# Depthwise convolution and layer norm between two matrix products: where the last taps, the sums, the norm and two roundings are done

**Trace summary.** One profiled execution on the slowest core, in us unless ns is written; L12 is line 12 of the kernel. 1 busy time (PEld: TensorE's weight loads), 2 busy tenths in 40 slices (PEclk: granted clock), 3 DMA queues, 4 the chain that ended last, 5 costly groups with the idle time before them and its releaser, 6 DMA issues.

```text
span 1279.2 us, 15852 instructions
## 1 busy us (share of the span) xinstructions
PE 1209.5 (95%) x6203; PEld 637.8 (50%) x6203; DVE 444.4 (35%) x885; ACT 291.6 (23%) x424; POOL 287.1 (22%) x117
## 2 busy tenths in 40 slices
PE   9999999999899998999899898989998998999995
PEld 8999997787533432343243234323432432343332
DVE  3899999913423120212112121202121121102116
ACT  5655556433500300020020002000200110030001
POOL 6999998584320000000000000000000000000001
PEclk9999999999999999999999999999998999999998
DMA  9966755256999999999999999999999999999993
GB/s 291 223 181 187 198 167 214 85 194 263 407 396 430 427 427 428 428 428 428 429 429 428 429 428 428 411 430 427 427 430 429 426 427 431 428 414 423 429 413 155
DMA packets 107777, 462.86 MB, mean 362 GB/s; under 512 B 10704, under 2 KB 76240, under 8 KB 80080
## 3 DMA queue, kind: packets, MB, share of 16 engines
q1 hardware_dynamic: 107728, 462.19, 90.2%
HBM read 460.02 MB, written 2.10 MB: 361 GB/s over the span
## 4 chain that ended last, share of the span: by engine, by line
PE 68%; DMA 25%; DVE 2%; ACT 2%; issue 1%; POOL 1%; SPq 1%; DVEq 0%; ACTq 0%
PE ps L1706 27%; DMA ring<-in_wu 25%; PE ps L1399 14%; PE ps L1770 9%; PE ps L1509 6%; PE ps L1577 4%; PE ps L1606 3%; ACT conv L862 1%; PE ps L1386 1%; POOL ring_r L608 1%; PE ps L1642 1%; PE ps L1459 1%; PE ps L1701 1%; PE ps L1655 1%; DMA ring<-in_xT 1%
## 5 line engine op out<-in xcount | busy, mean ns | idle before, releaser
L1706 PE MATMUL ps<-ring,conv 128*64 128x512 f32 x2016 | 453.5, 605 | 34.9 <-DMA ring<-in_wu 30.2
L1706 PEld LDWEIGHTS ps<-ring,conv 128*64 128x64 f32 x2016 | 148.0, 139 | 332.8 <-issue 297.6
L1770 PE MATMUL ps<-ring,par 128*64 128x512 f32 x992 | 219.7, 595 | 4.6 <-DVE par L1269 4.6
L608 POOL TENSOR_TENSOR ring_r<-ring,ring_r 128x2048 fp32r<-128x2048 f32 x46 | 213.6, 4661 | 35.1 <-ACT ring_r L707 35.0
L647 POOL TENSOR_TENSOR rstd<-mv,minus_half 128x1 f32<-128x1 f32 (+1 forms) x3 | 2.9, 959 | 899.3 <-DVE mv L1338 886.7
L1263 DVE TENSOR_TENSOR u<-u,ps 128x256 f32<-128x256 f32 x32 | 13.5, 422 | 435.0 <-ACT u L872 435.0
L984 DVE SCALAR_TENSOR_TENSOR ps<-u,par,ps 128x256 f32<-128x256 f32 x400 | 158.2, 485 | 4.7 <-ACT ps L765 4.7
L1770 PEld LDWEIGHTS ps<-ring,par 128*64 128x64 f32 x992 | 68.5, 137 | 142.6 <-issue 135.3
L1399 PE MATMUL ps<-x_hi,ring_r 128*128 128x272 f32 x960 | 125.5, 288 | 0.0
L1399 PEld LDWEIGHTS ps<-x_hi,ring_r 128*128 128x128 f32 x960 | 122.0, 188 | 0.2
L1285 DVE COPY y<-ps 64x1024 f32<-64x1024 f32 x31 | 38.0, 1227 | 230.2 <-PE ps L1770 227.2
(11 more groups left out here) (211 smaller groups left out, 764.1 us busy)
## 6 DMA issues: line engine op xcount, KB each, us to landing
ring<-in_wd SPq DMA_DIRECT2D x62, 2048.0 KB, 15.7
ring<-in_wg SPq DMA_DIRECT2D x61, 2048.0 KB, 15.2
ring<-in_wu SPq DMA_DIRECT2D x60, 2048.0 KB, 19.5
ring<-in_w SPq DMA_DIRECT2D x46, 1024.0 KB, 6.0
ring<-in_wg SPq DMA_DIRECT2D x6, 1024.0 KB, 7.8
ring<-in_wu SPq DMA_DIRECT2D x6, 1024.0 KB, 9.9
ring<-in_wd SPq DMA_DIRECT2D x4, 1024.0 KB, 15.3
ring<-in_xT SPq DMA_DIRECT2D x4, 544.0 KB, 7.2
```

The source lines that it names most:

```text
L608: nc.gpsimd.tensor_tensor(ring_r[:, lo_slot(c), :], ring[:, raw_slot(c), :], ring_r[:, hi_slot(c), :].bitcast(f32), ALU.subtract).then_inc ...
L1706: mm = nc.tensor.matmul(ps_gu[hh * SLOTS:(hh + 1) * SLOTS, :].rearrange("p (a f) -> p a f", a=2), xgT[:, 4 * m + c, q, :], ring[:, pair_of ...
L1770: mm = nc.tensor.matmul(ps_y[g * SLOTS:(g + 1) * SLOTS, nb, :], midT[:, f % 2, (f // 2) * SLOTS:(f // 2 + 1) * SLOTS], ring[:, s, g * 1024 ...
```

**Starting point.**

| what | value |
|---|---|
| median of three runs | 1280.78 us |
| the three runs | 1281.89, 1280.18, 1280.78 us |
| profiled execution, span from first to last instruction | 1279.2 us |
| PE busy, share of the span | 1209.5 us, 95% |
| DVE busy | 444.4 us, 35% |
| ACT busy | 291.6 us, 23% |
| POOL busy | 287.1 us, 22% |
| chain that ended last, by engine | PE 68%, DMA 25%, DVE 2%, ACT 2%, POOL 1% |
| mean granted TensorE clock, share of full speed | 0.986 |

**Reference program.**

```python
def conformer_conv(x, pw1_w, pw1_b, dw_w, dw_b, ln_g, ln_b, pw2_w, pw2_b):
    a, gate = jnp.split(x @ pw1_w + pw1_b, 2, axis=-1)          # 2048 -> 2 x 2048
    u = a * jax.nn.sigmoid(gate)
    u = lax.conv_general_dilated(                               # 31 taps, each channel by itself
        u, dw_w[:, None, :], window_strides=(1,), padding=[(CONV_WIDTH - 1, 0)],
        dimension_numbers=('NWC', 'WIO', 'NWC'), feature_group_count=u.shape[-1]) + dw_b
    u = jax.nn.silu(layer_norm(u, ln_g, ln_b))                  # over the 2048 channels
    return u @ pw2_w + pw2_b

# in reference(), DEPTH = 1
h = layer_norm(DEEPNORM_ALPHA * h + mix, ln_mix_g[i], ln_mix_b[i])
h = layer_norm(DEEPNORM_ALPHA * h + moe_ffn(h, ...), ln_ffn_g[i], ln_ffn_b[i])
```

**Patch.**

- Of the last channel tile, DVE takes 19 taps instead of 25 and starts its two running sums itself; PE takes eight taps as products with diagonal matrices, which ACT makes beforehand from the identity; ACT begins no sums there. DVE makes `u` of the last tile after all sums of the tile before it. One more addition joins PE's part.
- The sums over channels of tiles 4 to 13 (mean) and 0 to 14 (squares) are made with 32-column matrices of ones in four groups of rows of PSUM, copied by ACT with 1/32, and folded by one more product; only the last tiles are added at the end. Two of the squarings are moved ahead of the last tile's products.
- The norm chain: ACT squares the mean from PSUM; the Newton step is two products and one combined operation on DVE, with the factor -0.5 in the scaling; the mean is copied to SBUF after the first tile is scaled, and the fifth bank's priming waits for that copy.
- At the start, ACT makes the first sigmoid and the first two running sums ahead of the rounding of chunk 3; the split of the bias `b2` comes later on ACT and on POOL.
- POOL makes the rest of chunk 35 in four pieces of 512 columns; ACT's rounding of that chunk has moved.

```diff
--- before.py
+++ after.py
@@ -56,6 +56,8 @@
 BEGUN = 2
 SUMMED = 4
 DVE_TAPS = TAPS - BEGUN - SUMMED
+LAST_PE = 8
+LAST_DVE = TAPS - SUMMED - LAST_PE
 WARM = 16
 PIECES = (4, 2)
 WARM_PIECE = 2
@@ -65,7 +67,9 @@
 TILE_OPS = DVE_TAPS + 3
 SHIFT_TILES = 4
 SHIFTED = ((0, 4),)
-SQUARED = ((4, 8), (8, 12), (12, 14), (14, 15), (0, 4), (15, 16))
+SQUARED = ((4, 8), (8, 12), (12, 14), (0, 4), (14, 15), (15, 16))
+SQUARED_FIRST = 2
+QUARTER = 32
 NORMED = ((0, 1), (1, 2), (2, 4), (4, 8), (8, 12), (12, 16))
 
 
@@ -118,7 +122,9 @@
         terms = sb("terms", [P, TERMS, SEQ])
 
         mean_sb, rstd_c, var_c, newton = (terms[:, m, :] for m in range(TERMS - 4, TERMS))
-        minus_root, total_c, shift = (terms[:, m, :] for m in range(TERMS - 7, TERMS - 4))
+        total_c, shift = (terms[:, m, :] for m in range(TERMS - 6, TERMS - 4))
+        quarter_mean, quarter_sq = terms[:, 8, :], terms[:, 9, :]
+        diag = h_lo_all[:, 0, 256:256 + LAST_PE * P].rearrange("p (m c) -> p m c", c=P)
         minus_half = sb("minus_half", [P, TT])
         ones = sb("ones", [P, P])
         mean_w = sb("mean_w", [P, P])
@@ -201,7 +207,8 @@
         gfirst = ps[:, 7, small + 2 * TT * GROUPS:small + 2 * TT * GROUPS + TT]
         best_f = ps[:, 7, small + 32:small + 32 + 2 * TT].rearrange("p (t k) -> p t k", t=TT)
 
-        ps_shift, ps_mean, ps_var = ps[:, 5, 0:SEQ], ps[:, 5, 0:SEQ], ps[:, 4, 0:SEQ]
+        ps_shift, ps_mean, ps_var = ps[:, 5, 0:SEQ], ps[:, 5, 0:SEQ], ps[:, 4, SEQ:2 * SEQ]
+        ps_quarter_mean, ps_quarter_sq, ps_taps = ps[:, 5, 0:SEQ], ps[:, 4, 0:SEQ], ps[:, 2, 0:SEQ]
 
         ps_end = ps[:, 4:6, :]
         ps_gain = ps[:, 0:3, :]
@@ -243,8 +250,10 @@
         shift_ps, shifted = sem("shift_ps"), sem("shifted")
         centred = sem("centred")
         squared = sem("squared")
+        diag_s, taps_ps = sem("diag_s"), sem("taps_ps")
+        quarters_ps, quarters_sb = sem("quarters_ps"), sem("quarters_sb")
         var_in = sem("var_in")
-        root, root_2 = sem("root"), sem("root_2")
+        mean_sq, mean_kept, root = sem("mean_sq"), sem("mean_kept"), sem("root")
         var_ready = sem("var_ready")
         root_made = sem("root_made")
         pool_steps = sem("pool_steps")
@@ -361,6 +370,10 @@
 
             return s // 4 * 4 + 3 if kind != "down" else s + 1
 
+        def conv_ready(eng, k):
+
+            eng.wait_ge(taps, k * TILE_OPS + (TILE_OPS if k < KT - 1 else LAST_DVE + 3))
+
         def n_is(n, value):
 
             return isinstance(n, int) and n == value
@@ -608,6 +621,16 @@
                 nc.gpsimd.tensor_tensor(ring_r[:, lo_slot(c), :], ring[:, raw_slot(c), :],
                                         ring_r[:, hi_slot(c), :].bitcast(f32), ALU.subtract).then_inc(w_lo, 1)
 
+            def low_parts(n, c, parts):
+
+                pool.wait_ge(w_hi, n + 1)
+                size = 2048 // parts
+                for a in range(parts):
+                    cols = slice(a * size, (a + 1) * size)
+                    ins = nc.gpsimd.tensor_tensor(ring_r[:, lo_slot(c), cols], ring[:, raw_slot(c), cols],
+                                                  ring_r[:, hi_slot(c), cols].bitcast(f32), ALU.subtract)
+                ins.then_inc(w_lo, 1)
+
             def pool_sum(tile, j):
 
                 part = products_of(j)
@@ -655,17 +678,19 @@
             for n in range(1, PARTS):
                 if n not in DVE_LOWS:
                     low(n, n)
+            low_pass(0)
             pool.wait_ge(b2_hi, 1)
             nc.gpsimd.tensor_tensor(b2_parts[:, 1, :], b2_cols[:, :], b2_parts[:, 0, :].bitcast(f32),
                                     ALU.subtract).then_inc(b2_lo, 1)
-            low_pass(0)
             with pool.Fori(1, KT // 4 - 1) as i:
                 low_pass(i)
             low_pass(KT // 4 - 1, tiles=3)
             for a, b in SHIFTED:
                 shift_tiles(a, b)
             pool_sum(KT - 1, 3)
-            for n in range(W1_CHUNKS + 2, W_CHUNKS):
+            low(W1_CHUNKS + 2, 2)
+            low_parts(W1_CHUNKS + 3, 3, 4)
+            for n in range(W1_CHUNKS + PARTS, W_CHUNKS):
                 low(n, n % 4)
 
             for t in range(TT):
@@ -718,13 +743,17 @@
                     nc.scalar.activation(by_rows(ring_r[:, hi_slot(c), :])[:, ks, :],
                                          by_rows(ring[:, raw_slot(c), :])[:, ks, :], ACT.Copy
                                          ).then_inc(w_hi if last else w_first_hi[c], 1)
-            for n in range(2, PARTS):
-                high(n, n)
-
-
-            act.wait_ge(b2_s, 16)
-            nc.scalar.activation(b2_parts[:, 0, :], b2_cols[:, :], ACT.Copy).then_inc(b2_hi, 1)
+            high(2, 2)
             act.wait_ge(par_s, 16)
+
+            def square(c):
+
+                a, b = SQUARED[c]
+                if (a, b) in SHIFTED:
+                    act.wait_ge(centred, SHIFTED.index((a, b)) + 1)
+                else:
+                    conv_ready(act, b - 1)
+                nc.scalar.activation(squares[:, a:b, :], conv[:, a:b, :], ACT.Square).then_inc(squared, 1)
 
             def gates_of(i):
                 for j in range(4):
@@ -747,7 +776,16 @@
                         high(2 * tile + PARTS, 2 * j + PARTS)
                     else:
                         high(2 * tile + PARTS, 2 * j + PARTS)
+                        if last:
+                            for m in range(LAST_PE):
+                                k = LAST_DVE + m
+                                ins = nc.scalar.activation(diag[:, m, :], ident[:, :], ACT.Copy,
+                                                           scale=par[:, at + 5 + k:at + 6 + k])
+                            ins.then_inc(diag_s, 1)
                         gate()
+                        if last:
+                            for c in range(SQUARED_FIRST):
+                                square(c)
                         if isinstance(i, int) and tile == SHIFT_TILES + 1:
                             act.wait_ge(shift_ps, 1)
                             nc.scalar.activation(shift, ps_shift, ACT.Copy, scale=KT / SHIFT_TILES).then_inc(shifted, 1)
@@ -755,7 +793,7 @@
                         high(2 * tile + 1 + PARTS, 2 * j + 1 + PARTS)
                     act.wait_ge(made, tile + 1)
                     wait(act, taps, (tile - 1) * TILE_OPS)
-                    for m in range(BEGUN):
+                    for m in range(0 if last else BEGUN):
                         k = DVE_TAPS + m
                         tap = par[:, ds(at + 5 + k, 1)]
                         if m == 0:
@@ -763,7 +801,10 @@
                                                        scale=tap, bias=par[:, ds(at + 2, 1)])
                         else:
                             ins = nc.scalar.activation(running(j)[m], u[:, j % 2, k:k + SEQ], ACT.Copy, scale=tap)
-                    ins.then_inc(begun, 1)
+                    if not last:
+                        ins.then_inc(begun, 1)
+                    if first:
+                        high(PARTS - 1, PARTS - 1)
                     for m in range(SUMMED):
                         k = DVE_TAPS + BEGUN + m
                         ins = nc.scalar.activation(products_of(j)[:, m, :], u[:, j % 2, k:k + SEQ], ACT.Copy,
@@ -783,6 +824,8 @@
                                      running((j + 3) % 4)[1], ACT.Copy).then_inc(kept, 1)
 
             gates_of(0)
+            act.wait_ge(b2_s, 16)
+            nc.scalar.activation(b2_parts[:, 0, :], b2_cols[:, :], ACT.Copy).then_inc(b2_hi, 1)
             act.wait_ge(consts, N_CONSTS)
             nc.scalar.activation(ones_r[:, :], ones[:, :], ACT.Copy).then_inc(ones_r_s, 1)
             gates_of(1)
@@ -791,21 +834,19 @@
             gates_of(KT // 4 - 1)
 
 
-            for c, (a, b) in enumerate(SQUARED):
-                if (a, b) in SHIFTED:
-                    act.wait_ge(centred, SHIFTED.index((a, b)) + 1)
-                else:
-                    act.wait_ge(taps, (b - 1) * TILE_OPS + DVE_TAPS + (3 if b < KT else 2))
-                nc.scalar.activation(squares[:, a:b, :], conv[:, a:b, :], ACT.Square).then_inc(squared, 1)
-                if c == 2:
-                    high(W1_CHUNKS + 3, 3)
-                if c == len(SQUARED) - 2:
-                    preload(ACT.Abs_reciprocal_sqrt)
+            for c in range(SQUARED_FIRST, len(SQUARED) - 1):
+                square(c)
+            act.wait_ge(quarters_ps, 1)
+            nc.scalar.activation(quarter_mean, ps_quarter_mean, ACT.Copy, scale=1.0 / QUARTER).then_inc(quarters_sb, 1)
+            high(W1_CHUNKS + 3, 3)
+            act.wait_ge(quarters_ps, 2)
+            nc.scalar.activation(quarter_sq, ps_quarter_sq, ACT.Copy, scale=1.0 / QUARTER).then_inc(quarters_sb, 1)
+            preload(ACT.Abs_reciprocal_sqrt)
+            square(len(SQUARED) - 1)
+            act.wait_ge(sums, 1)
+            nc.scalar.activation(newton, ps_mean, ACT.Square).then_inc(mean_sq, 1)
             act.wait_ge(var_in, 1)
```

(125 more changed lines are left out.)

**Forecast.** The prediction took the chain between the first and second big matrix product as the bound. Tap and norm savings, set against GpSimd turns and late priming, gave a small gain: 1280.2 us, between 1278.2 and 1282.3 us.

**Outcome.** New time over old: 1.0019, so close to no change.

| | before | after |
|---|---|---|
| median | 1280.55 us (8 runs, 1280.01 to 1281.89) | 1282.78 us (8 runs, 1281.80 to 1286.21) |
| after / before | | 1.0019, 95% interval 1.0010 to 1.0028 |
| profiled execution: its time, its span | not listed, 1279.2 us | 1282.54 us, 1280.2 us |
| TensorE busy | 1209.5 us | 1206.4 us |
| tap sum of the last tile ready | 218.25 us | 216.75 us |

The change made the kernel slower by 2.2 us; that is small, but clear of noise. The table, read from both traces, follows the loss: 1.5 us are won with the taps, all of it is gone when the SiLU starts, 0.6 us more is lost by the start of the second product, and another 1.5 us by the last rounded chunk, some 75 us into it.

A forecast was written before the change was run, and what follows sets the result against it.

The forecast's parts named there:

- the strongest way to the other side: In the norm: every step loses a turn to GpSimd and TensorE then primes late, giving 1282.0 us; slower had chance 0.08.
- The tap sum 1.8 us earlier: Last channel tile: six VectorE taps fewer save 2.4 us; one more sum costs 0.45 us, the later gated input about 0.15 us.
- The shorter norm chain, 0.7 us more: Norm behind the tap sum: without a copy and a product ahead of the variance, it could give 0.7 us more.
- Turns with GpSimd: Norm steps on VectorE beside GpSimd's remainders: each step may wait for the next of four pieces, about 1.15 us.
- full alternation: VectorE and GpSimd taking turns throughout the norm: second product starts near 225 us, without any near 222 us.
- Late priming: TensorE ahead of the second product: the last priming pair, one matrix of which takes 1.12 us, waits for the copied mean.
- The early sigmoid worth 0.2 us at most: Kernel start: the first tile starts sooner, but the second waits for a weight chunk landing at 39.5 us; 0.2 us at most.
- A shift of the second product is a shift of the end: Behind the second product: work follows TensorE and the weight stream, so its start's shift was taken as the end's shift.

**Why the prediction was wrong.**

The prediction was a small gain, 1280.2 us with 1278.2 to 1282.3 us as its range and 8% for slower by over 0.2%; the kernel became 2.2 us slower, 1282.78 us (1.0019, 1.0010 to 1.0028). What it named as the strongest way to the other side, the norm's steps losing turns to GpSimd and a late priming, at 1282.0 us, is what happened, and a fall of TensorE's clock, which it did not have, came on top.

The main cause: the last steps of the layer norm came to lie inside GpSimd's work. With nothing else changed than GpSimd's two remainders being made ahead of the norm, each whole, the kernel takes 1281.16 us (0.9997, 0.9989 to 1.0006), so the loss is gone; the three steps that make the reciprocal root then take 0.42, 0.42 and 0.43 us, against 0.51, 1.38 and 1.37 us in the changed kernel, 2.0 us less in all. By the traces these 2.0 us only took back what was won, as the SiLU starts when it did before; the loss itself lies behind it, in a priming on TensorE that waited for a copy of the mean behind the delayed steps (0.6 us) and in a slower second product after that wait (1.5 us, some 1.0 us of it by TensorE's lower clock).

- **The tap sum 1.8 us earlier.** It was 1.5 us: 216.75 us against 218.25 us. The taps began 0.33 us later than before, not 0.15 us. The mechanism was right.
- **The shorter norm chain, 0.7 us more.** Nothing of either arrived: the SiLU of the first tile starts at 222.96 us, and at 222.95 us before. With GpSimd's remainders out of the way the chain from the tap sum to the SiLU took 4.20 us, against 4.70 us before, so 0.5 us was there to win. With four taps on TensorE instead of eight the tap sum is ready 1.6 us later and the SiLU starts only 0.5 us later (both counted from the start of the last tile's sigmoid); the time is the same within noise (1283.38 us). GpSimd's end set most of the pace, not the taps. No kernel took back the shorter chain or the folded sums alone.
- **Turns with GpSimd.** This is the step that failed: the term was sized too small. The prediction knew both ends, a second product near 225 us with full alternation and near 222 us without, and took a value between them as the likeliest; it started at 224.56 us. The trace before had shown a VectorE operation with two SBUF operands take 5.53 us behind a whole GpSimd operation; that was the evidence for the first end, and no row spoke for the other. The Trainium skill's page "SBUF — State Buffer", section "Who interferes with whom", says that such an operation contends with a GpSimd operation that reads SBUF, and that the shared ports are held for a whole instruction while the other engine waits; the trace agrees, with 1.38 us for an operation that takes 0.42 us alone. GpSimd's remainders also ended 1.4 us later than before, at 222.19 us: they began 0.6 us later, and the cutting and the turns made them 0.8 us longer. The prediction had said only that they would end no earlier.
- **Late priming.** It cost 0.6 us, between the SiLU and the second product: 1.60 us in the changed kernel, 0.98 us before. With the mean copied by ScalarE the priming waited no more, the second product started as early as before (20.00 us from the start of the last tile's sigmoid, against 19.98 us), and the kernel took 1282.24 us (1.0007, 0.9998 to 1.0017).
- **A term that was missing.** The prediction put nothing for TensorE's clock. TensorE paused 2.06 us ahead of the last priming, and its granted clock then stood at 0.51 and 0.64 in 224 to 228 us. In the profiled execution the distance to the kernel before grew from 0.6 us at the start of the second product to 2.1 us at its last chunk. One product without use in the pause kept the clock at 1.00, and the stretch from the second product's start to that chunk took 73.4 us instead of 74.4 us (72.9 us before): 1.0 us of the 1.5 us is the clock's, and what the other 0.5 us is stays open. But the median of that kernel was 1282.97 us. So this term is shown in traces only, and the timed runs do not confirm its size.
- **The early sigmoid worth 0.2 us at most.** Right: with ScalarE's old order at the start put back, a rounding ahead of the first sigmoid, the kernel took 1283.33 us, the same within noise.
- **A shift of the second product is a shift of the end.** This held for the later start: the first expert began 2.1 us later and the end came 2.2 us later. It did not hold for an earlier one: with GpSimd's remainders moved and the clock held by a further product behind the router, the first expert began 1.2 us earlier than before (from the start of the last tile's sigmoid), and the time was 0.9999 (0.9990 to 1.0008). In that kernel's trace the lead lasts to the last expert, where TensorE waited 1.98 us for weights instead of 1.45 us, its clock fell to 0.57, and the last 32 products took 8.78 us instead of 7.09 us. That is one execution; where the gain goes in the others stays open.

**What to carry to other kernels.**

Before making a chain on VectorE shorter, look at what GpSimd does at the new time of its steps: a step with two SBUF operands that took 0.42 us took 1.38 us beside it, and cutting GpSimd's work into four pieces gained 0.1 us, while moving that work into GpSimd's idle time gained 2.0 us at the end of the chain. With such a chain the first question is where GpSimd's work ends, and only then how much VectorE saves. Compare two traces from a common event and not by their clock times: here they lay up to 1.4 us apart at the start of the last tile. And where the profile gives two clear ends of a range, take the one that its rows show, not the middle.

**What the runs showed of the hardware.**

- Sixteen GpSimd operations of 0.42 us, back to back, kept a VectorE operation with two SBUF operands out to their end (3.10 us instead of 0.42 us); among four operations of 1.26 to 1.44 us each such VectorE operation waited for one at most.
- TensorE's granted clock fell to the 1.2 GHz level (0.50 to 0.51) behind pauses of 2.06 and 2.21 us in the norm, and stayed at 1.00 behind pauses of 1.1 and 1.24 us there. But behind the same pause of 2.4 us ahead of the taps it stayed at 1.00 in the changed kernel and stood at 0.50 in 208 to 212 us in the kernel with four taps, and behind a pause of 1.5 us at the router it fell in some kernels (to 0.57 in 330 to 334 us) and not in others (1.00). A pause's length alone did not tell.
- Where TensorE entered a loop at about 800 us, after a stall of 2.4 to 2.9 us without a visible wait, 64 products took 15.55 us with the clock at 0.66 in 800 to 804 us, and 15.66 us with a second stall of 1.49 us and the clock at 1.00. With eight small products more in TensorE's program, at 221 us, they took 21.7 us, with a second stall of 3.50 us and the clock down to 0.50; with one larger product in their place they took 15.65 us, and the time fell from 1287.63 us (1.0047) to 1282.97 us (1.0020).
